# Products of the identity on TensorE at five waits of a two-block kernel

**Profile.** The page is one execution under the profiler, slowest core; times in us unless marked ns, Lnnn a source line. Parts: engine busy times, 40 slices in busy tenths (PEclk is TensorE's granted clock), DMA queues, the critical chain, the costliest instruction groups (busy, mean ns, idle before and its releaser), DMA issues. The chain is left out here.

```text
span 2971.0 us, 69541 instructions
## 1 busy us (share of the span) xinstructions
PE 2730.1 (92%) x31106; PEld 1483.0 (50%) x31106; DVE 1173.1 (39%) x2615; ACT 608.0 (20%) x1253; POOL 265.3 (9%) x282
## 2 busy tenths in 40 slices
PE   6999999999989999979998989989987999999998
PEld 3567766766664445434333443433433555455553
DVE  4565556556633763172210221212013255423333
ACT  2324232433221100010000000000002344322222
POOL 1221122122200000010000000000000111110000
PEclk9999999999999999989999999999998999999999
DMA  5000000000006772358999999999994421042210
GB/s 206 25 27 21 17 24 26 21 21 18 33 5 255 285 265 74 121 234 341 430 430 431 431 430 431 430 431 430 431 430 188 147 59 37 0 132 64 59 39 29
DMA packets 188812, 557.41 MB, mean 188 GB/s; under 512 B 29452, under 2 KB 117026, under 8 KB 163958
## 3 DMA queue, kind: packets, MB, share of 16 engines
q1 hardware_dynamic: 188534, 553.19, 47.4%
HBM read 550.65 MB, written 2.24 MB: 186 GB/s over the span
## 5 line engine op out<-in xcount | busy, mean ns | idle before, releaser
L2336 PE MATMUL bank<-arena,xe 128*64 128x512 f32 x1024 | 348.4, 605 | 34.9 <-DMA gates<-in_exp_w_dram 24.4
L2336 PEld LDWEIGHTS bank<-arena,xe 128*64 128x64 f32 x1024 | 108.8, 139 | 185.3 <-issue 172.9
L673 PE MATMUL bank<-arena 128*128 128x512 f32 x384 | 192.7, 622 | 1.2 <-issue 1.2
L3360 PE MATMUL bank<-arena 128*128 128x512 f32 x384 | 175.3, 604 | 1.9 <-PEq L2655 1.9
L2336 PE MATMUL bank<-arena,hidT 128*64 128x512 f32 x512 | 171.6, 599 | 1.0 <-DMA gates<-in_exp_w_dram 0.8
L2788 PE MATMUL bank<-arena 128*128 128x512 f32 x320 | 145.1, 602 | 1.2 <-ACT arena L2936 1.2
L2336 PE MATMUL bank<-mg_ring,xe 128*64 128x512 f32 x256 | 119.2, 621 | 20.6 <-DMA u<-in_exp_w_dram 20.6
L2555 DVE TENSOR_TENSOR x<-x,bank 128x512 f32<-128x512 f32 x64 | 43.6, 686 | 228.5 <-PE bank L2374 228.5
L2548 DVE TENSOR_TENSOR hid<-hid,bank 128x512 f32<-128x512 f32 x32 | 19.8, 682 | 285.8 <-PE bank L2336 285.8
L2336 PE MATMUL bank<-ys,xe 128*64 128x512 f32 x256 | 114.5, 601 | 16.4 <-DMA arena<-in_exp_w_dram 15.7
L1539 DVE TENSOR_TENSOR pm<-bank,m_level 128x512 f32<-128x512 f32 x120 | 82.8, 690 | 103.1 <-PE bank L752 102.4
(11 more groups left out here) (523 smaller groups left out, 5484.8 us busy)
## 6 DMA issues: line engine op xcount, KB each, us to landing
arena<-in_exp_w_dram SPq DMA_DIRECT2D x96, 2048.0 KB, 26.8
gates<-in_exp_w_dram SPq DMA_DIRECT2D x24, 2048.0 KB, 29.2
ys<-in_exp_w_dram SPq DMA_DIRECT2D x24, 2048.0 KB, 26.7
mg_ring<-in_exp_w_dram SPq DMA_DIRECT2D x24, 2048.0 KB, 25.4
u<-in_exp_w_dram SPq DMA_DIRECT2D x24, 2048.0 KB, 29.9
ws_w<-in_ada_w_dram SPq DMA_DIRECT2D x40, 1024.0 KB, 5.5
arena<-in_odd_w_in_dram SPq DMA_DIRECT2D x32, 512.0 KB, 4.0
arena<-in_w_in_dram SPq DMA_DIRECT2D x24, 512.0 KB, 3.9
```

The source lines that it names most:

```text
L673: last = mm(to[:], wj[:, c, i, :], hT[:, c, 0:T], start=(c == 0), stop=(c == KT - 1))
L2336: r[e] = mm(out[a, :], lhs[j][:, a], w[:, j, 512 * c:512 * c + 512], start=(first and j == 0), stop=(last and j == len(lhs) - 1), skip_gro ...
L3360: last = mm(o[:], w[:, i, t, :], hT[:, t, :], start=(t == 0), stop=(t == KT - 1))
```

**Timings so far.**

| what | value |
|---|---|
| time, median of 3 runs | 2966.96 us (2966.84 to 2971.82) |
| the profiled execution, its own time | 2972.55 us |
| its span in the profile | 2971.0 us |
| PE (TensorE products) busy | 2730.1 us, 92% |
| DVE (VectorE) busy | 1173.1 us, 39% |
| ACT (ScalarE) busy | 608.0 us, 20% |
| mean granted TensorE clock | 0.977 |
| granted clock, 40 to 45 us (the scan begins) | 0.57 |
| granted clock, 1316 to 1340 us (router and ranks) | 0.50 |
| granted clock, 2275 to 2295 us (after the experts, start of the even mixer) | 0.50 |
| granted clock, 2604 to 2608 us (the odd mixer begins) | 0.57 |
| memory traffic, 1364 to 1476 us (experts) | 428 to 434 GB/s |

**Reference program.**

```python
# block 1 (x: 512 x 1024, ctx: 256 x 1024)
mod_x = silu(c) @ ada_w + ada_b
hc, h = modulate(ctx, csh1, csc1), modulate(x, sh1, sc1)      # norm, scale, shift
s_f, s_b = context_scan_states(hc, p, s0)
yx = token_mixer(h, p, s_f, s_b)                              # h @ w_in, scans, gates, w_out
x = layer_norm(ALPHA * x + gt1 * yx, ln1_g, ln1_b)
h = modulate(x, sh2, sc2)
aff = softmax(h @ router_w)
gate, idx = top_k(aff.T, 64)                                  # 64 tokens for each of 16 experts
hid = silu(h[idx] @ exp_w1) * (h[idx] @ exp_w3)
x = layer_norm(ALPHA * x + gt2 * segment_sum((hid @ exp_w2) * gate, idx), ln2_g, ln2_b)
# block 2
h = rms_norm(x, norm_g[0]) * (1 + scale) + shift
x = x + gate * even_mixer(h, even_w_in, even_w_out, ...)
h = rms_norm(x, norm_g[1]) * (1 + scale) + shift
x = x + gate * odd_mixer(h, odd_w_in, odd_w_out, na_rpb)
out = rms_norm(x, final_g)
```

**Patch.** A helper issues n products of the identity with the identity, broadcast to the width of its output, into a bank (or part of one) that no instruction reads before it is written again. Most of them are 128x512; those before the turns that end the expert stage are 128x128. They are placed in TensorE's program ahead of the waits named in the diff.

```diff
--- before.py
+++ after.py
@@ -140,6 +140,14 @@
         dve.wait_ge(self.turned, chunks[-1] + 1)
         dve.tensor_tensor(self.k.mod[:, at:at + n, :], self.out[:, chunks[0] * per:chunks[0] * per + n, :],
                           self.k.cols1[:, bias:bias + n].unsqueeze(2).to_broadcast([P, n, 3]), ALU.add).then_inc(self.added, 1)
+
+
+def idle_products(pe, k, o, n):
+
+    per = o.shape[1] // P
+    for _ in range(n):
+        pe.matmul(o.rearrange("p (a c) -> p a c", a=per), k.ident[:], k.ident[:].unsqueeze(1).to_broadcast([P, per, P]),
+                  start=True, stop=True, skip_group_check=True)
 
 
 class WeighedSums:
@@ -376,11 +384,14 @@
             pe.wait_ge(S["rows_in"], 16 * len(small))
             pe.transpose(k.bank[ROWS_BANK][:, 0:112], rows1[:], k.ident[0:112, 0:112]).then_inc(S["rows_turned"], 1)
             pe.transpose(k.bank[ROWS_BANK][:, 112:182], rows2[:], k.ident[0:70, 0:70]).then_inc(S["rows_turned"], 1)
+            idle_products(pe, k, k.bank[cond.row_banks[0]][:], 3)
             cond.product(pe, 2)
             turn(4)
             turn(5)
+            idle_products(pe, k, k.bank[cond.row_banks[1]][:], 4)
             cond.product(pe, 3)
             cond.to_channels(pe, chunks[-1])
+            idle_products(pe, k, k.bank[cond.row_banks[1]][:], 6)
 
 
 def shifted(own, dve, parts, w):
@@ -2021,9 +2032,12 @@
                         logits(t - 2)
                     if h == 1 and t >= 1:
                         turn(t - 1)
+            idle_products(pe, k, bank[6][:], 6)
             logits(NX - 2)
+            idle_products(pe, k, bank[6][:], 11)
             turn(NX - 1)
             logits(NX - 1)
+            idle_products(pe, k, bank[6][:], 4)
 
         @block.scalar
         def _(act):
@@ -2376,6 +2390,7 @@
 
             turn_affinities(0)
             turn_affinities(1)
+            idle_products(pe, k, bank[3][:], 17)
             gather(0, 0)
             turn_places(0)
             for q in range(PAIRS):
@@ -2429,6 +2444,7 @@
             for o in range(8):
                 scatter(PAIRS - 1, o)
             for t in range(NX):
+                idle_products(pe, k, bank[5][:, 3 * P:4 * P], (72, 28, 12, 12)[t])
                 pe.wait_ge(S["xn_made"], t + 1)
                 if t == 0:
                     pe.wait_ge(S["added"], PAIRS * 8)
@@ -2927,6 +2943,7 @@
                 for j in range(4):
                     mm(bank[6 + h][:, j * P:j * P + P], k.mod[:, ODD_OUT_ROW + 4 * h + j, 2:3].to_broadcast([P, P]), k.ident[:], start=True, stop=True)
             turn_rows(3)
+            idle_products(pe, k, bank[OUT_BANK[0]][:], 3)
 
         @block.scalar
         def _(act):
```

**Estimate beforehand.** TensorE waits for other engines or memory, then runs at half clock; experts are bound by weights. Gains of 2.0, 1.4, 0.9, 2.0 and 0.8 make 7.1 us, predicting 2959.9 us, range 2955.0 to 2966.0.

**After the run.** The kernel now needs 0.74% more time.

The changed kernel takes 2993.2 us (median of 4 runs, 2988.01 to 2997.18) against 2969.39 us before; the ratio is 1.0074 with a 95% interval of 1.0058 to 1.0090. The profiled execution took 2990.95 us, its span is 2989.4 us.

The account below looks back on a forecast made before the run.

Parts of the forecast that it names:

- the price: Added products at full clock: 7.13 / 16 = 0.45 us for a 128x512 product, about 0.13 us or less for a 128x128 one.
- 11, 17 and 72: Products claimed to fit: 11 (4.9 us) into 5.65 us, 17 (7.6 us) into 8.86, 72 small (at most 9.4) about filling 9.08.
- the prediction's strongest way to a slower end: Clock falls anyway, products double, 11, 17, 72 overrun by about 4, 6, 7 us: near 2983 us; slower by over 0.2%: 0.05.
- the clock's worth: Work behind TensorE's waits runs at 0.50 of full clock and costs double; keeping the clock up gives 7.1 us together.
- The scan's first products: Scan's start, at half clock from about 41 to 47.5 us with TensorE full at the end: 2.0 us back.
- the even mixer's: First projection after the experts, at half clock from 2292.9 to about 2296.9 us: gives 2.0 us.
- the last turn: Last turn after the experts: gives 0.9 us.
- the odd mixer's first 16: Start of the odd mixer: gives 0.8 us.
- the forecast sum: All gains on the path, from the scan's start to the odd mixer's start: together 7.1 us.
- the router and the gathering: Router's turn, mostly hidden behind VectorE's ranking, 0.4 us; 32 gathering products up to 2.0 us, half counted; 1.4 us in all.
- delays pass through the experts to the end: The 1.4 us before the experts reaches the end, as weight loads binding the experts restart when TensorE uses a buffer.

**Why the prediction was wrong.**

The main cause is overrun. A float32 product of the identity, 128x512, occupies TensorE for 0.88 us at full clock, one of 128x128 for 0.23 us (36 in 8.20 us), and with that the added products last longer than the waits they were put into: 9.7 us in a wait of 5.7, 14.8 in one of 8.9, 16.2 in one of 9.1. So the turn behind the first came 6.1 us after its rows were ready, the gathering products 3.9 us after theirs, and the first turn after the experts 7.0 us. TensorE turned from the engine that waits into the one waited for. With half the products the kernel was about 4.7 us faster than before instead of 22 us slower; with each product replaced by turns of the same columns, which take half the time (8.02 us for 72 instead of 16.24), the loss was gone as well (ratio 1.0005, 0.9995 to 1.0014).

The step that failed is the price. The prediction divided 7.13 us by the 16 records of the scatters' row and took 0.45 us for a product of 128x512; for one of 128x128 it took the price of a turn, 0.13 us. But the program has 8 scatters: the trace shows each float32 product as two records, while a turn shows one. The row of the gathering says the same, 32 records for the 16 products of one call. The true price made every fit false, 11, 17 and 72 alike. The Trainium skill, FP8 and Floating Point Precision, section "TensorE Precision Notes", says that true FP32 takes "4 passes through PE array". An estimate by that page, 4 x 512 columns at one column a cycle of 2.4 GHz, is 0.85 us; the trace agrees with its 0.88 us, though it shows two records, not four.

Two more points failed with it. The calls that stand last in a block, six before the scan, four after the router and three before the odd mixer, were given no cost. The six held up the common start of the scan: VectorE had nothing left to do after 41.4 us, TensorE was busy until 46.15, and ScalarE and VectorE began at 46.4 us (40.9 before). The four made the experts start some 1.4 us later, counted from the end of the affinities, and the three made the odd mixer's first product come 1.1 us later after the turn before it. And the prediction's strongest way to a slower end had the overruns of the filled waits right (4, 6 and 7 us; the rows give 4.1, 5.9 and 7.2) but for the wrong reason: it needed the clock to fall, and the clock stood at 1.00 in all these stretches.

What held: the clock's worth where it was claimed. The scan's first products went from 13.2 to 10.5 us (2.0 was forecast), the even mixer's from 15.8 to 13.8 (2.0), the last turn from 1.97 to 1.04 (0.9), the odd mixer's first 16 from 15.4 to 14.0 (0.8). With half the products the touched stretches sum to 7.1 us less, the forecast sum, and the kernel gained 4.7 us (1.5 to 8.0). That the sums agree is partly luck: the router and the gathering gave 0.4 us instead of 1.4, and the odd mixer's start 1.4 instead of 0.8, which did not reach the end (below). That delays pass through the experts to the end held too: without the products at the end of that stage the kernel was 12.8 us slower, with those alone 7.1 us.

A gain in one place didn't always reach the end, and the granted clock further on shows where it went. With half the products at the end of the experts alone, 2.8 us were saved there and none clear of the noise in the whole (ratio 1.0002, 0.9993 to 1.0011): the odd mixer took 3.0 us longer, 1.5 of them in its first products, which ran longer at the low clock (16.9 instead of 15.4 us), the rest some 290 us later. There the clock fell in the profiles of all six kernels with added products and not in that of the kernel before: with half the products everywhere, the same four products (8 records) took 6.04 us instead of 3.67, and the odd mixer 367.8 us instead of 366.4 although its start was 1.4 us faster. And the untouched scan and merge differ between 1242.9 and 1255.9 us over seven profiles, more than the whole gain; the longer ones are those with more time at the lower level (by the windows, 5.0 us lost to it in the shortest and 16.5 in the longest). What stays open is why the clock falls in these places in one execution and not in another; with one profile of each kernel, nothing here shows that the added products decide it.

**What to carry to other kernels.**

Before filling a wait, take the price of the filler from rows whose count you have held against the program: instructions and records are not the same number, and a float32 product counts twice where a turn counts once. Fill less than the wait, since an overrun costs all of itself (7.0 us at the first turn after the experts), while the clock gives back only half of the time that the work behind the wait spends at the lower level (0.9 us of a turn's 1.97). Read the granted clock of the untouched stretches as well before adding local gains up. Put nothing at the end of a block whose common start other engines wait for, unless it ends before they do.

**What was unexpected of the hardware.**

Turns alone hold the clock up here: in the kernel with turns in place of products, the windows over the end of the experts stand at 1.00 throughout, where the same windows of the kernel before have 0.81 and 0.50.

```profile
2268.00:2276.00 8.00, 8.00 (x72) 7.71 (x71) 7.83 (x13) 2.04 (x5) 0.00 (x0) 1.00 0.01 3
2276.00:2284.00 8.00, 5.64 (x50) 5.20 (x49) 7.86 (x14) 5.06 (x9) 0.00 (x0) 1.00 0.00 0
```

And equal waits are not followed by equally long stretches at the low clock: after waits of 1.87 and 1.88 us the odd mixer's first 16 products took 15.40 us in the kernel before and 16.92 us where only the end of the experts had been filled. That the filling did this is not shown, for the length differs without it too: the scan's first products took 13.2, 12.8 and 13.4 us in three profiles of kernels that are the same up to there.
